# Router product turned round, two weight conversions and one residual pass issued earlier, and three scan terms summed on GpSimd

**Trace summary.** How to read it: one execution, slowest core, us unless ns; L and a number is a source line. 1 busy time by engine, 2 the same in 40 slices (tenths; PEclk the granted TensorE clock), 3 DMA queues, 4 the chain that set the end, 5 groups by cost and what they waited for, 6 DMA issues and landing times.

```text
span 2089.1 us, 25418 instructions
## 1 busy us (share of the span) xinstructions
PE 1991.0 (95%) x9632; PEld 1622.9 (78%) x9632; DVE 1499.1 (72%) x1506; ACT 1128.6 (54%) x1138; POOL 95.3 (5%) x133
## 2 busy tenths in 40 slices
PE   5998989999997999998899999999999999999997
PEld 3766778887786988766888888888888888888886
DVE  4776566732465356666469898898988889798996
ACT  3455252222124423443457777777777777777774
POOL 0000000000010002133000000000000000000000
PEclk9999999999998989998989999999999999999999
DMA  9532435522573422300259999999999999999992
GB/s 344 162 112 91 141 101 191 171 80 96 196 248 116 152 64 81 101 21 1 67 211 370 371 352 370 339 368 363 359 364 334 363 372 362 349 353 372 357 365 103
DMA packets 245241, 487.38 MB, mean 233 GB/s; under 512 B 9104, under 2 KB 86032, under 8 KB 245008
## 3 DMA queue, kind: packets, MB, share of 16 engines
q1 hardware_dynamic: 233616, 443.97, 59.6%
q0 software_dynamic: 11520, 41.95, 5.8%
HBM read 484.84 MB, written 1.05 MB: 233 GB/s over the span
## 4 chain that ended last, share of the span: by engine, by line
PE 87%; DVE 5%; ACT 4%; issue 2%; DMA 1%; SPq 0%; DVEq 0%; ACTq 0%
PE psum L496 26%; PE psum L497 25%; PE psum L498 25%; PE psum L997 1%; ACT dense_hi L1141 1%; DMA buffer<-ada_first 1%; PE psum L967 1%; ACT psum L1306 1%; ACT buffer L1126 1%; DVE dense_lo L1526 1%; PE psum L981 1%; PE psum L467 1%; PE psum L823 1%; DVE buffer L1541 1%; PE psum L862 1%
## 5 line engine op out<-in xcount | busy, mean ns | idle before, releaser
L2082 DVE TENSOR_TENSOR weight_lo<-buffer,weight_hi 128x2048 fp32r<-128x2048 f32 x336 | 768.1, 2291 | 115.9 <-ACT weight_hi L1384 115.4
L1384 ACT ACTIVATE weight_hi<-buffer 128x2048 fp32r<-128x2048 f32 x336 | 644.3, 1920 | 249.3 <-PE psum L498 249.3
L1526 DVE TENSOR_TENSOR dense_lo<-buffer,dense_hi 128x2048 fp32r<-128x2048 f32 x76 | 174.2, 2293 | 270.3 <-ACT dense_hi L1141 270.3
L496 PE MATMUL psum<-weight_hi,slots_hi 128*128 128x512 f32 x896 | 354.8, 396 | 1.0 <-issue 1.0
L498 PE MATMUL psum<-weight_hi,slots_lo 128*128 128x512 f32 x896 | 350.1, 391 | 0.0
L497 PE MATMUL psum<-weight_lo,slots_hi 128*128 128x512 f32 x896 | 349.3, 390 | 0.0
L496 PE MATMUL psum<-h_hi,dense_hi 128*128 128x512 f32 (+1 forms) x816 | 314.5, 385 | 20.8 <-DVE h_lo L1498 18.7
L497 PE MATMUL psum<-h_lo,dense_hi 128*128 128x512 f32 (+1 forms) x816 | 310.1, 380 | 0.0
L498 PE MATMUL psum<-h_hi,dense_lo 128*128 128x512 f32 (+1 forms) x816 | 307.5, 377 | 0.0
L1141 ACT ACTIVATE dense_hi<-buffer 128x2048 fp32r<-128x2048 f32 x76 | 145.3, 1912 | 283.2 <-PE psum L498 283.2
L496 PEld LDWEIGHTS psum<-h_hi,dense_hi 128*128 128x128 f32 x816 | 158.0, 194 | 57.4 <-issue 22.2
(11 more groups left out here) (289 smaller groups left out, 2300.2 us busy)
## 6 DMA issues: line engine op xcount, KB each, us to landing
buffer<-moe_w_gate SPq DMA_DIRECT2D x112, 1024.0 KB, 6.8
buffer<-moe_w_up SPq DMA_DIRECT2D x112, 1024.0 KB, 7.0
buffer<-moe_w_down SPq DMA_DIRECT2D x112, 1024.0 KB, 7.2
buffer<-ada_rows POOLq DMA_DIRECT2D x80, 512.0 KB, 4.5
buffer<-ssd_w_in SPq DMA_DIRECT2D x20, 1024.0 KB, 5.2
buffer<-ffn_w_gate SPq DMA_DIRECT2D x11, 1024.0 KB, 5.2
buffer<-ffn_w_up SPq DMA_DIRECT2D x11, 1024.0 KB, 5.2
buffer<-ab_w_in SPq DMA_DIRECT2D x9, 1024.0 KB, 5.3
```

What stands on the lines that cost most here:

```text
L496: pe.matmul(dst, wh, xh, start=start, stop=False)
L1384: act.activation(WH[u % PAIRS][:], raw[u % RAWS], ACT.Copy).then_inc(m_hi, 1)
L1526: dve.tensor_tensor(DWL[r][:].rearrange(flat), DRAW[r], DWH[r][:].rearrange(flat).bitcast(F32), ALU.subtract).then_inc(lo_done, 1)
L2082: dve.tensor_tensor(WL[u % PAIRS][:], raw[u % RAWS], WH[u % PAIRS][:].bitcast(F32), ALU.subtract)\
```

**Old kernel.**

| what | value |
| --- | --- |
| median of 3 executions | 2092.19 us (2089.91 to 2098.52) |
| profiled execution, its own time | 2090.96 us |
| span of the profile | 2089.1 us |
| PE busy (9632 instructions) | 1991.0 us (95%) |
| DVE busy | 1499.1 us (72%) |
| ACT busy | 1128.6 us (54%) |
| POOL busy | 95.3 us (5%) |
| scan, 892 to 1008 us | PE busy 104.47 us of 116 |

**Computes.**

```python
def modulate(x, g, shift, scale):
    return rmsnorm(x, g) * (1 + scale) + shift
...
    # ssd_scan, for each direction; y is their sum
    y_diag = jnp.einsum('bcgrls,bcsgrp->bclgrp', cb[:, :, :, None] * lmat, xdt)
...
    y_off = jnp.einsum('bclgn,bcgrpn->bclgrp', cc, prev) * decay_in
    return (y_diag + y_off).reshape(b, L, SSD_HEADS, SSD_HEADDIM), final
...
    # ssd_output
    y = y + xs.astype(jnp.float32) * d_skip.astype(jnp.float32)[:, None]
...
    # moe_ffn
    logits = (h @ router).astype(jnp.float32)
    top_v, top_i = lax.top_k(logits, TOP_K)
    w = jax.nn.softmax(top_v, axis=-1)
    for e in range(N_EXPERTS):
        out = out + gates[..., e:e + 1] * swiglu(h, wg[e], wu[e], wd[e])
```

**Modification.** In the scan, GpSimd sums the two carried terms and then the skip term into one tile (`carried`), and `outputs` passes that one tile through the identity instead of three. The router product has the router as the stationary operand and 256 tokens as the moving one; VectorE copies the 8 x 256 result out, and TensorE turns it back to tokens by experts in the midst of the token transposes. ScalarE converts the first two expert weight units ahead of the token copies. In the prologue VectorE makes each low half one tile earlier.

```diff
+        LTT = RSTD[:, L:2 * L]
...
                 pe.wait_ge(xd_ready, 6 * g + 3 * c + 3 if g else 5 + c)
-                pe.wait_ge(ys_ready, 4 * g + 2 * c + 2)
+                pe.wait_ge(carry_ready, 2 * g + c + 1)
...
-                    pe.matmul(psum[:, bank, cols], XS[:, c, cols], ident, start=True, stop=False)
-                    for d in range(2):
-                        pe.matmul(psum[:, bank, cols], YO[:, 2 * c + d, cols], ident, start=False, stop=False)
+                    pe.matmul(psum[:, bank, cols], YO[:, 2 * c, cols], ident, start=True, stop=False)
...
-                for b in range(LB):
-                    last = pe.matmul(psum[:, 5 + 2 * b, 0:NE], HT[:, k, b * P:(b + 1) * P],
-                                     small("router")[:, k * NE:(k + 1) * NE], start=k == 0, stop=k == KD - 1)
+                last = pe.matmul(psum[0:NE, 5, 0:L], small("router")[:, k * NE:(k + 1) * NE], HT[:, k, 0:L],
+                                 start=k == 0, stop=k == KD - 1)
             last.then_inc(lg_raw, 1)
             pe.wait_ge(so_added, 8)
+
+            def logits_to_tokens():
+
+                pe.wait_ge(lt_ready, 1)
+                for b in range(LB):
+                    last = pe.matmul(psum[:, 7, b * NE:(b + 1) * NE], LTT[0:NE, b * P:(b + 1) * P], ident[0:NE, 0:NE],
+                                     start=True, stop=True)
+                last.then_inc(lg_turned, 1)
...
                     last = pe.transpose(psum[:, n, t * P:(t + 1) * P], HT[:, 4 * half + t, b * P:(b + 1) * P], ident)
+                    if n == 0 and t == 2:
+                        logits_to_tokens()
...
+            for u in range(2):
+                act.wait_ge(raw_ready[u], 16)
+                act.activation(WH[u][:], raw[u], ACT.Copy).then_inc(m_hi, 1)
             for n in range(4):
...
-                    act.wait_ge(raw_ready[u % RAWS], 16 * (v * (UNITS // RAWS) + u // RAWS + 1))
-                    if not first or u >= PAIRS or (not isinstance(v, int) or v):
-                        act.wait_ge(m_unit, UNITS * v + u - PAIRS + 1)
-                    act.activation(WH[u % PAIRS][:], raw[u % RAWS], ACT.Copy).then_inc(m_hi, 1)
+                    if not isinstance(v, int) or v or u >= 2:
+                        act.wait_ge(raw_ready[u % RAWS], 16 * (v * (UNITS // RAWS) + u // RAWS + 1))
+                        if not first or u >= PAIRS or (not isinstance(v, int) or v):
+                            act.wait_ge(m_unit, UNITS * v + u - PAIRS + 1)
+                        act.activation(WH[u % PAIRS][:], raw[u % RAWS], ACT.Copy).then_inc(m_hi, 1)
...
+            def carried(g, c):
+
+                pool.wait_ge(ys_ready, 4 * g + 2 * c + 2)
+                pool.wait_ge(xd_ready, 6 * g + 3 * c + 3 if g else 5 + c)
+                po.step(pool.tensor_tensor(YO[:, 2 * c, :], YO[:, 2 * c, :], YO[:, 2 * c + 1, :], ALU.add))
+                pool.tensor_tensor(YO[:, 2 * c, :], YO[:, 2 * c, :], XS[:, c, :], ALU.add).then_inc(carry_ready, 1)
...
             skipped(0, 0)
             skipped(0, 1)
+            carried(0, 0)
+            carried(0, 1)
...
                 for n in (0, 1):
                     weighted(g, n)
+                carried(g, 0)
                 pool.wait_ge(yd_ready, 4 * g)
                 stepped(g, 1)
                 skipped(g, 1)
+                carried(g, 1)
...
                 if k == 0:
                     split(0, 0)
+                    low(0, 0)
                 elif k >= 2:
-                    low(0, k - 2)
-            low(0, KD - 2)
+                    low(0, k - 1)
             low(0, KD - 1)
...
             dve.wait_ge(lg_raw, 1)
-            st.step(dve.tensor_copy(LG, psum[:, 5:8:2, 0:NE]))
+            dve.tensor_copy(LTT[0:NE, :], psum[0:NE, 5, 0:L]).then_inc(lt_ready, 1)
+            dve.wait_ge(lg_turned, 1)
+            st.step(dve.tensor_copy(LG, psum[:, 7, 0:LB * NE].rearrange("p (b e) -> p b e", b=LB)))
```

More of the change, by code:

```diff
@@ L304, in build @@
             sem(n) for n in ("dt_exp_in", "dt_exp", "a_ready", "dec_raw", "dec_ready", "sw_ready"))
+        carry_ready = sem("carry_ready")
         rows_raw, rows_ready = sem("rows_raw"), sem("rows_ready")
@@ L323, in build @@
         m_yl, acc_done, back_ready = sem("m_yl"), sem("acc_done"), sem("back_ready")
+        lt_ready, lg_turned = sem("lt_ready"), sem("lg_turned")
         htl_done, ht_ready = sem("htl_done"), sem("ht_ready")
@@ L1467, in skipped @@
                                    per_head(small("ssd_d")[:, g * REP:(g + 1) * REP]), ALU.mult).then_inc(xd_ready, 1)
+            def carried(g, c):
[3 more added lines that the diff above has]
+                pool.tensor_tensor(YO[:, 2 * c, :], YO[:, 2 * c, :], XS[:, c, :], ALU.add).then_inc(carry_ready, 1)
+            po = Tally(pool, pool_step)
             for n in (2, 3, 4, 5, 0, 1):
```

**Outcome.** Change in run time: +0.58%.

The kernel after took 2104.37 us in the median (2100.96 to 2105.85, 6 executions), against 2092.49 us (2089.91 to 2098.52) for the kernel before. The ratio is 1.0058, with a 95% interval of 1.0046 to 1.0069. The forecast was 2085 us, within 2077 to 2091 us.

The account below looks back on a forecast made before the run. TensorE was taken to bound the experts, so earlier stages' gains shift the end equally. Scan 3 us net, router 3 us, conversions under 0.5 us and prologue 1 us made about 7 us: 2085 us, range 2077 to 2091.

Parts of the forecast that it names:

- The wait priced at a steady clock: Scan, each group's first step: two GpSimd adds cost 2.3 us, the step saves 1.3 us, about 1 us lost per group.
- the strongest way to the other side: GpSimd wait idles TensorE, clock falls more often in scan, stays low in router: 2096 us; slower by over 0.5% had 0.03.
- The products taken away: Scan: 17 to 20 us of TensorE work goes; groups' third steps and the last steps give back about 7 us.
- The router: Router: wide instructions raise the clock, so product, transposes and gathers shorten, less about 1 us for copy and turn; 3 us gained.
- The early weight conversions: Before the token copies: conversions fill idle ScalarE time and free the slot copies, gaining under 0.5 us.
- The prologue: Kernel start: the first product, which waited for the low half, starts 1.2 us earlier, and 1 us is kept.

**Why the prediction was wrong.**

**The main cause.** The scan grew from 124.1 to 134.5 us. In each of its four groups TensorE now stands idle ahead of the first output step, until GpSimd has added the carried and skip terms (12.8 us in four gaps, 1.9 to 4.0 us each, against 2.7 us in two gaps before). Behind the last three of these gaps its granted clock falls to 0.50, which is 1.2 GHz (in the second group from 923 to 939 us; from 939 us it is 1.00 again), so the instructions behind the gap take about twice as long, and VectorE and ScalarE wait for them. With the same wait filled by twelve throw-away products in each group, the scan took 122.9 us and the kernel 2093.72 us (ratio to before 1.0005, interval 0.9994 to 1.0016), where the kernel as changed took 2104.37 us. The 11.6 us between those two scans are thus lost through the half clock behind the wait.

As far as the runs show, it takes both together, the late step and the half clock behind it. A late first step at a high clock cost nothing (that is the run with the filling, 122.9 us). A lower clock without the late step cost nothing that shows either: with one identity product and no sums at all, the scan was granted 0.81 and took 122.5 us, against 122.7 us at 0.88 with throw-away products added.

**The wait priced at a steady clock: the step that failed.** The prediction saw the wait: two adds of 1.04 us behind VectorE's last product, about 2.3 us, less 1.3 us of products saved, so 1 us lost in each group. The adds took 1.26 us each. More to the point, with one identity product behind it the length of the wait costs nothing that shows: with the clock held up by filling, the scan is 122.9 us, and with neither wait nor sums it is 122.5 us. A likely reason, not tested, is slack: before the change the sums of squares behind that first step had once to wait 1.0 us for ScalarE anyway. What costs is the speed of the work behind the gap: in each of the last three groups the 16 small instructions of the sums of squares took 3.58 us in place of 1.95. The prediction named this only as the strongest way to the other side, at 2096 us (measured: 2104.37 us), and it weighed it far too lightly: slower by over 0.5% had 0.03.

The Trainium skill says in "TensorE: Matmul & The Clock Gate", section "What's actually happening", that a throttled clock is the default and activity releases it; this trace agrees, since throw-away products with no use for the result were enough to hold the scan's clock at 0.91 in place of 0.77. By that rule the wait had to be priced at both clocks.

The Trainium skill's "GPSIMD Engine Reference", section "Elementwise — side-by-side cycle accounting", has GpSimd's add of two tensors at 1.96 times VectorE's time. That is for N = 2048 in float32. The trace roughly agrees at 512 elements a partition: 1.26 us for the add against 0.69 us for a VectorE product of the same size, 1.8 times.

**The products taken away: a second term that was mis-sized.** By the prediction's estimate some 17 to 20 us of TensorE work were to go, of which about 7 us were to be gained, in the third step of each group and at the end. The work went, but with two of three products removed and no sums at all the scan only shortened from 124.1 to 122.5 us, and the kernel's time did not move (2091.70 us, ratio 0.9999, interval 0.9988 to 1.0009). ScalarE's exponentials took over in the chain of waits (20.5% of it, from 13.7%), and the granted clock fell from 0.89 to 0.81, while TensorE's busy time from 892 to 1004 us fell from 100.5 to 94.4 us. How much each took could not be separated: with six throw-away products at each of two places in a group the clock rose to 0.88, but the scan stayed at 122.7 us, and the filling takes TensorE time itself.

**The two terms are not independent.** With the wait and all three products the scan took 140.9 us, 16.8 us more than before, at a granted clock of 0.83. With the wait and one product it took 10.4 us more. Removing the products is worth 6.4 us behind the wait and 1.6 us without it. A sum of terms that are each read by themselves could not give this. Behind the three products the length of the wait may cost as well, since 0.83 is no lower than the 0.81 at which the kernel without sums lost nothing; how the 16.8 us split was not tested.

**The router.** 3 us were expected; the stretch from the product to the first expert went from 20.2 to 20.1 us. The wide form did help TensorE: the product took 6.4 us instead of 7.0, and the clock had risen when the transposes began (1.00 from 1086.5 to 1089.2 us, where before they ran at 0.50). But the logits reached VectorE 7.5 us after the start of the product, not 7.0, because of the copy and the turn. The positions then waited for VectorE. Timeline of the kernel after:

```profile
1080.16 6.36 PE L940 MATMUL psum<-buffer,buffer 128*8 128x256 f32 x16 [3.50 <-ACT buffer L1137]
...
1087.67 0.17 DVE L2031 COPY buffer<-psum 128x16 f32<-128x16 f32 x1 [0.70 <-PE psum L949]
...
1090.13 2.48 DVE L2053 TENSOR_TENSOR tokens_lo<-psum,tokens_hi 128x512 fp32r<-128x512 f32 x4
...
1092.53 0.17 DVE L2056 COPY buffer<-psum 128x16 f32<-128x16 f32 x1
...
1093.99 0.55 PE L978 MATMUL psum<-one_hot_first,tokens_hi 128*128 128x256 f32 x1 [2.56 <-DVE one_hot_second L2078]
```

The last position product began at 1091.06 and took 0.37 us, but the positions are copied at 1092.53, when VectorE has finished 2.48 us of low halves (L2053): 12.4 us after the start of the product, against 12.5 us before. Before the change it was VectorE that waited, for the last position product (L955):

```profile
1080.33 0.18 DVE L2027 COPY buffer<-psum 128x16 f32<-128x16 f32 x1 [0.49 <-PE psum L955]
```

When the gathers start at 1093.99, TensorE has stood idle for 2.56 us, and its clock is at 0.50 again until 1099.3 us, as it was before. So the gathers take 6.3 us, as they did before. The step that failed here is the one that let all of TensorE's gain, and the higher clock with it, through to the gathers.

**The early weight conversions.** Under 0.5 us was expected of them. ScalarE made them during the router product, where it had been idle. With them, the router and the prologue changed and only the scan put back to its old form, the kernel took 2093.74 us (ratio to before 1.0000, interval 0.9990 to 1.0011).

**The prologue.** The first product was to start 1.2 us earlier, of which 1 us was to be kept. This step was right in size: from the first modulated row to the first product with a low half it is now 4.25 us, where it was 5.53 us, so 1.3 us are gained. The total doesn't show it, since the first modulated row itself came anywhere from 36.7 to 40.4 us in the eight traces of this study: at 37.6 us in that of the kernel before, and at 40.1 us in that of the kernel after.

**What to carry to other kernels.**

Before a term is moved off TensorE to a slower engine, look for what TensorE does while that engine works. If it stands idle there, price everything behind the gap at the half clock too, up to where the trace shows the clock back. Here a wait of about 2.7 us in each group cost nothing that showed while TensorE was kept busy in it, and 11.6 us of scan when it was not. Put such a sum where its user is further away (with the sum made for the second chunk of each group alone, two steps ahead of its use, the kernel took 2093.51 us, ratio to before 0.9999), or leave the term on TensorE.

Work removed from the busiest engine is only worth what the next chain of waits lets through: here an estimated 17 to 20 us of it gave 1.6 us of scan.

**What was not expected of the hardware.**

Throw-away products paid for themselves. Twelve float32 products of 128 x 128 in each group (24 instructions, 2.84 us in the second group) made the scan 11.6 us shorter, by raising its granted clock from 0.77 to 0.91.

The gaps were short: in the second group 2.89 us of idle time fell in a stretch of 8 us that was granted 0.93, and the next 8 us were granted 0.50.

The mean clock of a stage did not tell its loss. Over the whole scan the clock was 0.76 in the kernel as changed, which lost 10.4 us, and 0.81 in the one with fewer products and no sums, which lost nothing. With the sums and all three products it was 0.83, and the scan lost 16.8 us.

On GpSimd, an add of two plain tiles of 128 x 512 took 1.26 us, and a product of such a tile with a broadcast column 1.04 us.
